# The forgetting mixer ahead of the mixer with sinks, and compressed tiles between the selected ones

### What does this kernel compute?

```python
def diff_attention(...):      # 2 softmax maps a head, all earlier keys
    sc = einsum(qi, kt) - m * dist
    a = softmax(where(dist >= 0, sc, NEG_INF))
    w = a[:, :, 0] - lam * a[:, :, 1]
def swa_sink_attention(...):  # window of 128 keys, a sink logit in the softmax
    sc = einsum(q, kb) - m * dist
    p = softmax(concatenate([where(valid, sc, NEG_INF), sink]))[..., :-1]
def forgetting_attention(...):  # all earlier keys, a learned decay instead of the slope
    sc = einsum(qi, k) + ci[..., None] - cum[:, :, None, :]
    sc = where(tpos[:, None] >= kpos[None, :], sc, NEG_INF)
def nsa_attention(...):       # three maps from the same queries, summed with gates
    sc = einsum(qi, kc) - m * dc        # kc: 63 compressed keys
    pc = softmax(where(cvalid, sc, NEG_INF)) * cvalid
    o_cmp = einsum(pc, vc)
    o_sel = ...  # 16 of 16 blocks are selected: all earlier keys
    o_win = ...  # window of 512 keys
    o = einsum([o_cmp, o_sel, o_win], sigmoid(gate_logit))
```

### Which lines change?

The mixers become five stretches: diff, fox, swa, cmp with sel, win. In the stretch of cmp and sel, steps alternate: one of cmp, one of sel, for the same head and the same query tile. cmp reads the queries that sel loaded, so it has no loads of its own. There are two lanes of buffers; cmp has lane 0 (its bias table), all other mixers lane 1. Buffers of scores, probabilities and outputs are now chosen by the step and not by the tile. Some of the tiles lie in x1, which is free at that time. All 28 slopes and the 4 sinks are loaded once, ahead of the first queries, and not one by one with each job.

```diff
-GROUPS = [
-    dict(name="diff", rounds=4, k=32, prev=7, q=(C_DQ, 64, 32), kk=(C_DK, 64, 32), v=(V_D, 64, 0), y=(0, 64, 0), job=0),
-    dict(name="swa", rounds=2, k=64, prev=1, q=(C_SQ, 128, 64), kk=(C_SK, 64, 0), v=(V_S, 64, 0), y=(256, 128, 64), job=8),
-    dict(name="fox", rounds=2, k=64, prev=7, q=(C_FQ, 128, 64), kk=(C_FK, 128, 64), v=(V_F, 128, 64), y=(512, 128, 64), job=12),
-    dict(name="cmp", rounds=2, k=64, prev=0, q=(C_NQ, 128, 64), kk=None, v=None, y=(768, 128, 64), job=16, gate=0),
-    dict(name="sel", rounds=2, k=64, prev=7, q=(C_NQ, 128, 64), kk=(C_KS, 0, 0), v=(V_KS, 0, 0), y=(768, 128, 64), job=20, gate=1),
-    dict(name="win", rounds=2, k=64, prev=4, q=(C_NQ, 128, 64), kk=(C_KW, 0, 0), v=(V_KW, 0, 0), y=(768, 128, 64), job=24, gate=2),
-]
+GROUPS = dict(
+    diff=dict(name="diff", k=32, prev=7, q=(C_DQ, 64, 32), kk=(C_DK, 64, 32), v=(V_D, 64, 0), y=(0, 64, 0), job=0),
+    swa=dict(name="swa", k=64, prev=1, q=(C_SQ, 128, 64), kk=(C_SK, 64, 0), v=(V_S, 64, 0), y=(256, 128, 64), job=8),
+    fox=dict(name="fox", k=64, prev=7, q=(C_FQ, 128, 64), kk=(C_FK, 128, 64), v=(V_F, 128, 64), y=(512, 128, 64), job=12),
+    cmp=dict(name="cmp", k=64, prev=0, q=None, kk=None, v=None, y=(768, 128, 64), job=16, gate=0),
+    sel=dict(name="sel", k=64, prev=7, q=(C_NQ, 128, 64), kk=(C_KS, 0, 0), v=(V_KS, 0, 0), y=(768, 128, 64), job=20, gate=1),
+    win=dict(name="win", k=64, prev=4, q=(C_NQ, 128, 64), kk=(C_KW, 0, 0), v=(V_KW, 0, 0), y=(768, 128, 64), job=24, gate=2),
+)
+STRETCHES = [(("diff",), 4), (("fox",), 2), (("swa",), 2), (("cmp", "sel"), 2), (("win",), 2)]
...
-        neg_slope = at_("neg_slope", [P, 2])
-        sink = at_("sink", [P, 2])
-        neg_sink = at_("neg_sink", [P, 2])
+        neg_slope = at_("neg_slope", [P, NJOBS])
+        sink = at_("sink", [P, NH])
+        neg_sink = at_("neg_sink", [P, NH])
...
+        bias_side = at_("bias_side", [P, 2, 256])
+        probs = x1[:, 0:4, :]
+        probs_t = x1[:, 4:6, :].rearrange("p a (b q) -> p a b q", q=P)
...
+        qb_side, ka_side, kb_side = ([at_(f"{n}_side{i}", [P, T], F32R) for i in range(2)] for n in ("qb", "ka", "kb"))
+        vb_side = [x1[:, 6 + i, 0:NT * HD].rearrange("p (t d) -> p t d", t=NT) for i in range(2)]
...
+class Stretch:
+    def __init__(self, names, rounds, before):
+        self.mixers = [Mixer(GROUPS[n]) for n in names]
+        self.rounds, self.n = rounds, len(names)
+        self.period = 16 * self.n
+        self.lanes = [1] if self.n == 1 else [0, 1]
+        self.steps = before.steps + before.period * before.rounds if before else 0
+        self.biased = before.biased + 2 * before.rounds * sum(m.has_bias for m in before.mixers) if before else 0
+        self.valued = before.valued + 2 * before.rounds * sum(m.has_values for m in before.mixers) if before else 0
+        self.split = before.split + 8 * before.rounds * (before.mixers[-1].prev >= 4) if before else 0
+        self.factored = before.factored + before.rounds * before.factors_per_round if before else 0
+        self.factors_per_round = 8 if self.mixers[0].is_diff else 16 * sum("gate" in m.g for m in self.mixers)
+        self.loaded = [(before.loaded[lane] + 16 * before.rounds * before.loads_of(lane)) if before else 0 for lane in range(2)]
+    def mixer_of(self, lane):
+        return self.mixers[self.lanes.index(lane)] if lane in self.lanes else None
+    def loads_of(self, lane):
+        m = self.mixer_of(lane)
+        return m.loads if m else 0
+    def at(self, k):
+        m = self.mixers[k % self.n]
+        return m, self.lanes[k % self.n], k // self.n // 8, k // self.n % 8
+    def done(self, lane, b):
+        return self.n * (8 * b + 7) + self.lanes.index(lane) + 1
...
-            if not m.is_fox:
-                sp.dma_start(neg_slope[:, b:b + 1], neg_slopes[ds(it * 2 + (m.g["job"] + b), 1), :].rearrange("a p -> p a"),
-                             allow_slow_non_contiguous=True).then_inc(s_load[b], 16)
-            if m.is_swa:
-                sp.dma_start(sink[:, b:b + 1], swa_sinks[0:1, ds(it * 2 + b, 1)].to_broadcast([P, 1])).then_inc(s_load[b], 16)
...
+        def rounds_of(eng, job):
+            for st, before in zip(stretches, [None] + stretches[:-1]):
+                for b in range(2):
+                    for lane in st.lanes:
+                        last = next((s for s in reversed(stretches[:stretches.index(st)]) if lane in s.lanes), None)
+                        job(st, 0, lane, b, last and number(last, last.rounds - 1, last.done(lane, b)))
+                with eng.Fori(0, st.rounds - 1) as it:
+                    for b in range(2):
+                        for lane in st.lanes:
+                            job(st, it + 1, lane, b, number(st, it, st.done(lane, b)))
         @block.sync
         def _(sp):
-            for m in mixers:
-                if m.is_fox:
+            sp.dma_start(neg_slope[:, :], neg_slopes[:, 0:1].rearrange("j a -> a j").to_broadcast([P, NJOBS]),
+                         allow_slow_non_contiguous=True).then_inc(s_slopes, 16)
+            sp.dma_start(sink[:, :], swa_sinks[0:1, :].to_broadcast([P, NH])).then_inc(s_slopes, 16)
+            def load(st, it, lane, b, before):
+                m = st.mixer_of(lane)
+                if not m.loads:
+                    return
+                if m.is_fox and isinstance(it, int) and b == 0:
                     sp.wait_ge(s_ones, 5)
-                with sp.Fori(0, m.rounds) as it:
-                    for b in range(2):
-                        at = it * 16 + (m.steps + 8 * b + 8)
-                        sp.wait_ge(s_qk, at)
-                        sp.wait_ge(s_max, at)
-                        if m.is_swa:
-                            sp.wait_ge(s_sink, at)
-                        load_job(sp, m, it, b)
+                if before is not None:
+                    sp.wait_ge(s_qk, before + 16)
+                    sp.wait_ge(s_max, before + 16)
+                load_job(sp, m, it, b, lane)
+            rounds_of(sp, load)
         @block.gpsimd
         def _(pool):
             pool.memset(nil[:, :], 0.0).then_inc(s_ones, 1)
             pool.wait_ge(s_ones, 1)
-            for m in mixers:
-                if m.is_swa:
-                    for n, t in enumerate((*cq, *ck)):
-                        pool.memset(t[:, :].bitcast(F32), 1.0).then_inc(s_ones, 1)
-                        pool.wait_ge(s_ones, n + 2)
-                with pool.Fori(0, m.rounds) as it:
-                    for b in range(2):
-                        if not m.is_cmp:
-                            v0, vi, vj = m.g["v"]
-                            cols = ds(it * vi + (v0 + b * vj), HD) if vi else slice(v0 + b * vj, v0 + b * vj + HD)
-                            pool.wait_ge(s_pv, it * 16 + (m.steps + 8 * b + 8))
-                            pool.tensor_tensor(pool_spare[:, b:b + 1], nil[:, :], nil[:, :], ALU.add).then_inc(s_idle, 1)
-                            pool.tensor_tensor(vb[b][:, :, :], v_tok[:, :, cols],
-                                               nil[:, :].rearrange("p (a d) -> p a d", a=1).to_broadcast([P, NT, HD]),
-                                               ALU.add).then_inc(s_vb, 1)
-                        if m.is_fox:
-                            continue
-                        dist = dists[m.name]
-                        pool.wait_ge(s_load[b], it * (16 * m.loads) + (m.load_sum + 16 * m.loads))
-                        pool.wait_ge(s_max, it * 16 + (m.steps + 8 * b + 8))
-                        if m.is_swa:
-                            pool.tensor_tensor(neg_sink[:, b:b + 1], nil[:, :], sink[:, b:b + 1], ALU.subtract).then_inc(s_nsink, 1)
-                        pool.tensor_tensor(bias[:, b, 0:dist.shape[1]], dist[:, :],
-                                           neg_slope[:, b:b + 1].to_broadcast([P, dist.shape[1]]), ALU.mult).then_inc(s_bias7, 1)
+            for n, t in enumerate((*cq, *ck)):
+                pool.memset(t[:, :].bitcast(F32), 1.0).then_inc(s_ones, 1)
+                pool.wait_ge(s_ones, n + 2)
+            pool.wait_ge(s_slopes, 32)
+            def prepare(st, it, lane, b, before):
+                m = st.mixer_of(lane)
+                if m.has_values:
+                    v0, vi, vj = m.g["v"]
+                    cols = ds(it * vi + (v0 + b * vj), HD) if vi else slice(v0 + b * vj, v0 + b * vj + HD)
+                    if before is not None:
+                        pool.wait_ge(s_pv, before + 16)
+                    pool.tensor_tensor(pool_spare[:, 4 * lane + b:4 * lane + b + 1], nil[:, :], nil[:, :], ALU.add).then_inc(s_idle, 1)
+                    pool.tensor_tensor(lanes[lane]["vb"][b][:, :, :], v_tok[:, :, cols],
+                                       nil[:, :].rearrange("p (a d) -> p a d", a=1).to_broadcast([P, NT, HD]),
+                                       ALU.add).then_inc(s_vb, 1)
+                if m.has_bias:
+                    dist = dists[m.name]
+                    if before is not None:
```

(124 more changed lines are left out.)

87 lines of the change are left out of this document (42 added, 45 removed).

### What does the profiler show before the change?

The page is one execution under the profiler, slowest core; times in us unless marked ns, Lnnn a source line. Parts: engine busy times, 40 slices in busy tenths (PEclk is TensorE's granted clock), DMA queues, the critical chain, the costliest instruction groups (busy, mean ns, idle before and its releaser), DMA issues. The chain is left out here.

```text
span 2208.8 us, 37012 instructions
## 1 busy us (share of the span) xinstructions
PE 1874.1 (85%) x12241; PEld 1191.7 (54%) x12242; DVE 846.6 (38%) x2088; ACT 384.5 (17%) x961; POOL 319.8 (14%) x678
## 2 busy tenths in 40 slices
PE   5999999569999999798648787898789878889980
PEld 4455559557767788443525454445445545444550
DVE  2211110157744467513345323233324332434335
ACT  2100000037744467311100000000000000000002
POOL 0200000112200021001022212112211212111210
PEclk8999999769958789899569999999999999999995
DMA  6855210223533145301509999999999999999995
GB/s 229 305 165 169 96 57 1 42 60 76 114 80 69 47 100 115 154 0 31 250 10 398 423 423 424 422 397 425 423 420 383 425 423 423 400 408 375 412 393 230
DMA packets 108323, 541.02 MB, mean 245 GB/s; under 512 B 21013, under 2 KB 49805, under 8 KB 74437
## 3 DMA queue, kind: packets, MB, share of 16 engines
q1 hardware_dynamic: 88632, 492.00, 58.3%
q0 software_dynamic: 19600, 47.83, 5.8%
HBM read 518.96 MB, written 42.28 MB: 254 GB/s over the span
## 5 line engine op out<-in xcount | busy, mean ns | idle before, releaser
L1178 PE MATMUL bank<-wg,xe_t 128*64 128x256 f32 x1760 | 234.7, 426 | 87.7 <-DMA wu<-in_exp_w_up 85.0
L1178 PEld LDWEIGHTS bank<-wg,xe_t 128*64 128x64 f32 x1760 | 158.3, 154 | 183.9 <-issue 139.3
L1198 PE MATMUL bank<-wd,act_t 128*64 128x512 f32 x880 | 201.0, 597 | 35.0 <-ACT act_t L1231 34.0
L1209 DVE TENSOR_TENSOR xe_mid<-bank,gain_half 128x512 f32<-128x512 f32 x55 | 38.0, 692 | 486.9 <-PE bank L1162 485.9
L346 PE MATMUL bank<-x,win 128*128 128x512 f32 x480 | 209.2, 593 | 1.9 <-ACT x L383 1.9
L1178 PE MATMUL bank<-wu,xe_t 128*64 128x256 f32 x1760 | 200.4, 379 | 0.0
L1215 ACT ACTIVATE act_h<-bank 128x256 f32<-128x256 f32 (+1 forms) x64 | 26.5, 414 | 980.8 <-PE bank L1178 750.9
L1178 PEld LDWEIGHTS bank<-wu,xe_t 128*64 128x64 f32 x1760 | 144.5, 137 | 45.4
L1241 POOL TENSOR_TENSOR pool_idle<-ones 128x1 f32<-128x1 f32 x254 | 48.3, 190 | 758.8 <-DVE oe L1237 626.0
L1917 ACT ACTIVATE probs<-probs,low 128x128 f32<-128x128 f32 (+3 forms) x224 | 148.7, 664 | 39.7 <-DVE low L1975 37.5
L346 PEld LDWEIGHTS bank<-x,win 128*128 128x128 f32 x480 | 90.8, 191 | 109.0 <-issue 106.3
(11 more groups left out here) (298 smaller groups left out, 2189.4 us busy)
## 6 DMA issues: line engine op xcount, KB each, us to landing
wg<-in_exp_w_gate SPq DMA_DIRECT2D x64, 2048.0 KB, 14.7
wu<-in_exp_w_up SPq DMA_DIRECT2D x64, 2048.0 KB, 21.4
wd<-in_exp_w_down SPq DMA_DIRECT2D x64, 2048.0 KB, 21.8
ada<-in_ada_w SPq DMA_DIRECT2D x24, 1024.0 KB, 5.9
qk_rows<-xt POOLq DMA_DIRECT2D x28, 512.0 KB, 3.5
qb<-qk_rows SPq DMA_DIRECT2D x40, 256.0 KB
ka<-qk_rows SPq DMA_DIRECT2D x32, 256.0 KB
kb<-qk_rows SPq DMA_DIRECT2D x32, 256.0 KB
```

Source lines behind the costliest of these rows:

```text
L1178: mm = pe.matmul(gate_up[buf][h * HB:(h + 1) * HB, i, 0:DF // 2], rows_of_chunk(k, full), w[:, k, h * DF // 2:(h + 1) * DF // 2], **ends)
L1198: mm = pe.matmul(bank[half * HB:(half + 1) * HB, DOWN, :], flat[:, at:at + HB], w, **ends)
```

### How long did it take before?

| | us |
|---|---|
| time, median of three | 2206.69 |
| profiled execution, its time | 2210.61 |
| its span | 2208.8 |
| TensorE busy in the span | 1874.1 (85%) |
| VectorE busy | 846.6 (38%) |
| DMA, mean over the span | 245 GB/s |

### Faster or slower?

The kernel now needs 1.0% less time.

The new kernel takes 2178.07 us, the median of nine runs (2172.45 to 2194.91), against 2206.69 us before (2191.61 to 2212.59); the ratio is 0.9895, with a 95% interval of 0.986 to 0.9931. The profiled execution took 2185.57 us, with a span of 2183.9 us. The means of these runs are 2181.7 and 2204.8 us, 23.1 us apart; the medians are 28.6 apart, because the runs of the new kernel fall into two groups and its median lies in the faster one.

What follows compares the result with a forecast made beforehand. The prediction took the heads to be bound by TensorE, paced by its granted clock. Savings of 14 (fox), 8 (swa) and 13 (pair), minus 8 for the slopes' load, made 27 us less: 2179 us, range 2163 to 2198.

Steps and rivals of the forecast that it cites:

- Fox behind diff, 14 us less: In the heads: the forgetting mixer, started behind diff at full clock, takes 86 us instead of 100.2, 14 us less.
- Swa, 8 us less: In the mixer with sinks: same work, warm start, no small loads of slopes and sinks; 44 us against 51.6, 8 less.
- Cmp between the tiles of sel, 13 us less: In the pair: sel's long tiles hold the clock up through cmp; 95 us against 108.2 before, 13 less.
- The full-clock part: In the pair: about 25 us of TensorE for cmp and about 60 for sel at full clock, 86 us together.
- The cold start: At the pair's start: an estimated 9 us more, as swa leaves the clock at half.
- the sentence that the clock should hold once it is up: In the pair: between sel's long tiles the clock, once up, should hold; no separate size given.
- The load of all slopes ahead of the heads, 8 us more: At the heads' start: loading 28 slopes, 3584 elements of 4 bytes, ahead of the first queries adds an estimated 8 us.
- The way to a slower kernel: In the pair: cmp's tiles keep half clock throughout, some 165 us instead of 95, time about 2250; slower overall given 0.05.

### Why the prediction came out right

The prediction was 2179 us (2163 to 2198), faster; measured were 2178.07 us in the median of nine runs and 2182 us in the mean of 21. The main cause of the gain is TensorE's granted clock. TensorE has the same instructions in the attention heads before and after (4367 in both windows), and in the first profile of each kernel about 118 us of them ran at half clock before and about 56 after. Over the runs of the new kernel, too, the time goes with the clock: 13 of 21 took 2172 to 2182 us at a mean clock of 0.925 to 0.931, and 8 took 2185 to 2195 us at 0.918 to 0.923. The prediction named that cause. Its sum was closer than its terms were.

In what follows fox is the forgetting mixer, swa the mixer with sinks, cmp and sel the mixers over compressed and selected keys, and the pair is cmp and sel with their steps alternating.

- **Fox behind diff, 14 us less: right.** It was argued that fox behind diff has the full clock. It took 86.0 us instead of 100.2, and 86.0 to 86.2 in all eight profiles with that order.
- **Swa, 8 us less: wrong in kind.** The step was that swa starts warm, is freed from waits for small loads, and takes 44 us. It took 49.4 us in the first profile, against 51.6 before, and 41.1 in another of the same kernel. Its length is one of two, by whether the clock falls inside it, and no single figure was right.
- **Cmp between the tiles of sel, 13 us less: right in direction, both of its parts mis-sized.** The full-clock part was set at 86 us; a pair that never left full clock took 94.3. Its jobs at full clock take 24.1 us each, where the two apart showed 22.0: 15.3 for a job of sel (three took from 797.62 to 843.41 us in the kernel before) and 8 times 0.84 us for a step of cmp at full clock (three took from 740.26 to 742.78). The cold start was set at 9 us; against 94.3 it cost 6 to 10, a second dip included. The first profile had 100.2 us for the pair and 8.0 us of gain. Also, the sentence that the clock should hold once it is up failed: in two of the seven profiles with the pair it dipped again in the pair's second job.
- **The load of all slopes ahead of the heads, 8 us more: wrong.** GpSimd, which waits for it, went on 5.1 us after its issue, and most of that lay under its own first work. The first exponential came at 476.45 us instead of 475.84; counted from the end of TensorE's last matmul ahead of the heads it came after 11.8 to 13.3 us in nine profiles with this load, against 11.0 before, so the cost is 0.8 to 2.3 us. In the new kernel SyncE also spent 2.04 us on issuing the load of the sinks, and the first load of queries behind it was issued at 468.13 us instead of 466.26. The estimate of 8 had no row behind it for a load of many elements: 28 times as many took 5.1 to 6.3 us from issue to use, where 128 had taken 2.6.
- **The way to a slower kernel**, cmp's tiles keeping the clock at half through the whole pair, did not occur in any profile: it was to take some 165 us for the two, and the pair took 94 to 104.

So 14 + 8 + 13 - 8 = 27 stands against 14.2 + 2.2 + 8.0 - 0.6 = 23.8 in the first pair of profiles. Swa and the pair gave 10.8 us less than forecast and the load cost 7.4 less: the errors largely cancelled, and that was luck. So was the nearness of the median, 2178.07 us: it lies in the faster group of runs, while the mean is 3 us above the forecast.

What each part is worth, as the mean of the runs without it less that of the new kernel's 21 runs (2182 us); each difference is uncertain by 5 to 7 us (95%), and the first and third row compare runs from different chips:

| left out of the new kernel | mean, us | costs |
|---|---|---|
| the order (swa ahead of fox again) | 2198.4 | 16.4 |
| the single load, in swa alone | 2190.7 | 8.7 |
| the pair (cmp and sel apart) | 2186.5 | 4.5 |

So the cost of leaving out the pair is not told from zero by these means; the profiles show it, with 94 to 104 us for the pair and 105.5 and 109.6 for cmp and sel apart behind swa. The order is the largest part, but it needs the others: with the order alone the mean was 5.9 us below before (the interval of its ratio just reaches 1), with the single load alone 5.2 and not told from zero, with the two together 17.7. Two things seem to join them. First, and shown, where the clock falls in swa, whatever comes next starts at half: behind swa, fox took 100 us where it takes 83.5 to 86 warm, while the pair pays 6 to 10. Second, and in part argued, how often the clock falls in swa depends on how fully TensorE is occupied there. In all seven profiles in which it fell it did so within 2.2 us of one wait, for the loads of swa's third job: 2.5 to 2.6 us with small loads of slope and sink for each job, 0.9 to 1.3 us without. With the small loads it fell in three profiles of three; without them it fell in four of seven, and the other three had waits of 0.9 to 1.3 us too. With these loads put back into the new kernel the runs under 2184 us went from 8 of 12 to 3 of 12. With one more matmul in each step of swa, the clock stayed at 1.00, swa took 44.2 us and not 49, and all six runs were at or under 2179.24 us. That more work for TensorE took less time shows that the clock weighs more in swa's length than the amount of work. It doesn't tell whether the short tiles or the wait bring the clock down, since the added work also cut this wait from 1.3 to 0.5 us. A kernel with the wait gone and the work unchanged would tell; it was not run.

The Trainium skill, TensorE: Matmul & The Clock Gate, section "What's actually happening", describes a gate that passes half or all of the pulses by how busy TensorE has been recently. The levels agree: the stretches here show 0.50 and 1.00, with values between only in windows that hold a change. The same section says that the ramp at a kernel's start is run-variable, because the gate's window runs freely. If that holds for a fall as well, one kernel should not always meet it alike, and so it was: of four profiled executions of the new kernel three have the clock down, at 0.58, 0.78 and 0.74 as the mean of 690 to 700 us, and the fourth kept 1.00 and took 10.7 to 15.7 us less. The place hardly varied: the three falls came 0.4 to 1.2 us behind the same wait. No run here shows the reason that the section gives.

What stays open, beside what brings the clock down: why the pair takes 24.1 us a job at full clock and not 22. This exponential of sel in the new kernel shows a wait that comes back in the pair's jobs:

```profile
780.00 0.61 ACT L1987 ACTIVATE x<-x,low 128x384 f32<-128x384 f32 x1 [1.34 <-DVE low L2049]
```

ScalarE waited 1.34 us there for VectorE's row extreme, and TensorE was busy for 18.86 of 20 us between 740 and 760. That short tiles leave the long ones too little lead is a guess; it was not tried. Nor is it known whether the single load gains less in the old order, as its mean there is uncertain by some 6 us.

### What carries over to other kernels?

Look for stages in which TensorE is thinly loaded, and read the granted clock there and in the stage behind: the fall is paid for twice, and the second payment can be the larger (here 10.7 us in swa and 16.6 in fox behind it, between two profiles in the old order, the faster with the single load). Put such a stage behind the costly ones or mix it with dense ones, and look in it for a short wait of TensorE for a load. A matmul without use in each step is worth a trial: here, with 32 of them, six runs of six took at most 2179.24 us. It costs something where the clock would have lasted (44.2 us for swa against 41.1). When a kernel's runs fall into two groups, profile one of each before any difference of a per cent is explained from a single trace.

### What was not expected of the hardware?

- Small loads of slope and sink in each job of swa, with which one wait of TensorE was 2.5 us and not 1.3, moved the mean by 8.5 us (uncertain by some 6).
- Identical executions of the kernel differed by 15.6 us, and swa and the pair behind it make more than that (41.1 against 49.2 us, and 94.3 against 104.0). The clock fell in one and not in the other behind a wait of the same 1.3 us.
- TensorE reported busy without a gap is no sign that the clock is kept. In cmp, in the kernel before, it was busy for 38.00 of 38.00 us at 0.51, and fox, busy all the time, had run for about 39 us (from 635) when the clock came back, where the pair of the new kernel had it back after 16 to 26 in four profiles.
- One load of 3584 elements of 4 bytes each was through within 5.1 to 6.3 us of its issue in nine profiles, while one of 128 elements took 2.6.
